# A depthwise convolution on VectorE in the order of the projection pairs, with sample taps as products and sums, and the weight splits moved to VectorE

## What was changed

The weight splits of both projections go from GpSimd to VectorE: four ahead of the normalisation, two after each gated product, six after the low parts of the normalised activations. The prompt taps of the six chunks run as up to two chains that start as their chunks become ready; a gated product is inserted after 12 taps and then after every 13. The sample taps of all eight chunks become products over all 31 taps, followed by reductions; so TensorE and ScalarE no longer handle the samples of chunks 6 and 7. The sum over channels takes the chunks in another order, and ScalarE rounds each SiLU result directly after the next SiLU. Two weight tiles of the second projection fewer are rounded ahead of the convolution's end.

```diff
-CONV_DVE, CONV_PE = ((0, 1), (2, 3), (4, 5)), (6, 7)
+CONV_DVE, CONV_PE = (0, 1, 2, 3, 4, 5), (6, 7)
+FIRST_PACE, PACE = 12, 13
...
+            wprod = sb("wprod", [P, 2, SB, ST, CW], F32, z)
...
                     pe.wait_ge(s_dg, d + 1)
                     T.matmul(PCV[n][:, 0, 0:NP], diag[:, d % NDIAG, :], up[:, k, i:i + NP],
-                             start=(i == 0), stop=(i == CW - 1))
-                    T.matmul(PCV[n][:, 1, 0:NS], diag[:, d % NDIAG, :], us[:, k, :, i:i + ST],
                              start=(i == 0), stop=(i == CW - 1)).then_inc(s_dgu, 1)
             for k in CONV_PE:
                 pe.wait_ge(s_cvp[k], 1)
-            for k in range(KC):
+            pe.wait_ge(s_cvs, 1)
+            order = (0, 1, 2, 3, 6, 7, 4, 5)
+            for k in order:
                 pe.wait_ge(s_cvp[k], 1)
                 for a in range(2):
                     m = T.matmul(PB[0][:, a, 0:HALF], ones, cv[:, k, a * HALF:(a + 1) * HALF],
-                                 start=(k == 0), stop=(k == KC - 1))
+                                 start=(k == order[0]), stop=(k == order[-1]))
             m.then_inc(s_ms, 1)
             for k in range(KC):
                 pe.wait_ge(s_csq, k + 1)
...
             norm(2)
             for i in range(16):
-                if T_PW1 + LOOK + i < T_PW2 + KC:
+                if T_PW1 + LOOK + i < T_PW2 + 2:
                     hi(T_PW1 + LOOK + i)
                 if i % 2:
                     m = i // 2
...
             for n, k in enumerate(CONV_PE):
                 act.wait_ge(s_dgu, CW * (n + 1))
-                ch.done(A.activation(cv[:, k, 0:NP], PCV[n][:, 0, 0:NP], ACT.Identity, bias=pc("bdw", k)))
-                A.activation(cv[:, k, NP:NT], PCV[n][:, 1, 0:NS], ACT.Identity, bias=pc("bdw", k))\
+                A.activation(cv[:, k, 0:NP], PCV[n][:, 0, 0:NP], ACT.Identity, bias=pc("bdw", k))\
                     .then_inc(s_cvp[k], 1)
...
             for k in range(KC):
                 act.wait_ge(s_ln, k + 1)
                 A.activation(cv[:, k, :], cv[:, k, :], ACT.Silu, bias=pc("lnb", k)).then_inc(s_si, 1)
-            for k in range(KC):
-                act.wait_ge(s_si, k + 1)
-                A.activation(hh[:, k, :], cv[:, k, :], ACT.Copy).then_inc(s_hh, 1)
-            for t in range(T_PW1 + LOOK + 16, T_PW2 + KC):
+                if k:
+                    act.wait_ge(s_si, k)
+                    A.activation(hh[:, k - 1, :], cv[:, k - 1, :], ACT.Copy).then_inc(s_hh, 1)
+            act.wait_ge(s_si, KC)
+            A.activation(hh[:, KC - 1, :], cv[:, KC - 1, :], ACT.Copy).then_inc(s_hh, 1)
+            for t in range(T_PW2 + 2, T_PW2 + KC):
                 hi(t)
             act.wait_ge(s_out, 16 * 15)
             for t in range(T_WQ[1], T_WQ[1] + LOOK):
...
             residual(T_OUT, 0)
             retrieval(0)
             experts(0)
+            for t in range(T_PW1, T_PW1 + 4):
+                dve.wait_ge(s_hi, t + 1)
+                V.tensor_tensor(ring_lo[:, ring_slot(t), :], raw[raw_buffer(t)][:],
+                                ring_hi[:, ring_slot(t), :].bitcast(F32), ALU.subtract).then_inc(s_lo, 1)
             norm(2)
             ch.done(V.memset(up[:, :, 0:CW - 1], 0.0))
             dve.wait_ge(s_conv, 16 * KC)
...
-            n_glu = 0
-            for grp in CONV_DVE:
-                while n_glu <= max(grp):
-                    glu(n_glu)
-                    n_glu += 1
-                dve.wait_ge(s_u, 3 * n_glu)
+            def sample_taps():
+
+                w = par[:, PC["wdw"][0]:PC["wdw"][0] + KC * CW].rearrange("p (k i) -> p k i", i=CW)
+                dve.wait_ge(s_u, 3 * KC)
+                for k in range(0, KC, 2):
+                    ch.sync()
+                    for t in range(ST):
+                        ch.done(V.tensor_tensor(wprod[:, :, :, t, :], us[:, k:k + 2, :, t:t + CW],
+                                                w[:, k:k + 2, :].unsqueeze(2).to_broadcast([P, 2, SB, CW]), ALU.mult))
+                    ch.sync()
+                    ch.done(V.tensor_reduce(cv[:, k:k + 2, NP:NT], wprod.rearrange("p k b t i -> p k (b t) i"),
+                                            X, ALU.add))
                 ch.sync()
-                at = {}
-                for i in range(CW):
-                    if i % 7 == 6 and n_glu < KC:
+                V.tensor_tensor(cv[:, :, NP:NT], cv[:, :, NP:NT],
+                                pc("bdw", 0, KC).unsqueeze(2).to_broadcast([P, KC, NS]), ALU.add).then_inc(s_cvs, 1)
+
+            def low(t):
+                dve.wait_ge(s_hi, t + 1)
+                V.tensor_tensor(ring_lo[:, ring_slot(t), :], raw[raw_buffer(t)][:],
+                                ring_hi[:, ring_slot(t), :].bitcast(F32), ALU.subtract).then_inc(s_lo, 1)
+
+            glu(0)
+            for t in range(T_PW1 + 4, T_PW1 + 6):
+                low(t)
+            n_glu, n_tap, next_glu, left = 1, 0, FIRST_PACE, list(CONV_DVE)
+            active, done, at = [], {m: 0 for m in CONV_DVE}, {}
+            sampled = False
+            while left or active:
+                while left and len(active) < 2 and left[0] < n_glu:
+                    active.append(left.pop(0))
+                    dve.wait_ge(s_u, 3 * (active[-1] + 1))
+                if n_glu == KC and not left and not sampled:
+                    sample_taps()
+                    sampled = True
+                for m in list(active):
+                    i = done[m]
+                    w = pc("wdw", CW * m + i)
+                    if i == 0:
+                        tap = V.tensor_scalar(cv[:, m, 0:NP], up[:, m, 0:NP], w, pc("bdw", m), ALU.mult, ALU.add)
+                    else:
+                        dve.wait_ge(s_v, at[m])
+                        tap = V.scalar_tensor_tensor(out=cv[:, m, 0:NP], in0=up[:, m, i:i + NP], scalar=w,
+                                                     in1=cv[:, m, 0:NP], op0=ALU.mult, op1=ALU.add)
+                    done[m] += 1
+                    n_tap += 1
+                    if i == CW - 1:
+                        tap.then_inc(s_cvp[m], 1)
+                        active.remove(m)
+                    else:
+                        ch.done(tap)
+                        at[m] = ch.n
+                    if n_tap >= next_glu and n_glu < KC:
                         glu(n_glu)
+                        for t in range(T_PW1 + 4 + 2 * n_glu, min(T_PW1 + 6 + 2 * n_glu, T_PW2 + 2)):
+                            low(t)
                         n_glu += 1
-                    for m in grp:
-
-                        if i:
-                            dve.wait_ge(s_v, at[m])
-                        for a0, c0 in ((up[:, m, i:i + NP], cv[:, m, 0:NP]),
-                                       (us[:, m, :, i:i + ST], cv[:, m, NP:NT].rearrange("p (b t) -> p b t", b=SB))):
-                            w = pc("wdw", CW * m + i)
-                            if i == 0:
-                                tap = V.tensor_scalar(c0, a0, w, pc("bdw", m), ALU.mult, ALU.add)
-                            else:
-                                tap = V.scalar_tensor_tensor(out=c0, in0=a0, scalar=w, in1=c0,
-                                                            op0=ALU.mult, op1=ALU.add)
-                            if i == CW - 1 and c0.shape != cv[:, m, 0:NP].shape:
-                                tap.then_inc(s_cvp[m], 1)
-                            else:
-                                ch.done(tap)
-                        at[m] = ch.n
+                        next_glu = n_tap + PACE
             dve.wait_ge(s_ms, 1)
 
             ch.step(V.tensor_scalar(tok2(sg[:, 0, :]), both(PB[0]), 1.0 / D, None, ALU.mult))
...
                                        op0=ALU.mult, op1=ALU.mult).then_inc(s_ln, 1)
-            for k in range(KC):
-                dve.wait_ge(s_si, k + 1)
             lo_parts([cv[:, k, :] for k in range(KC)], "ln")
+            for t in range(T_PW2 + 2, T_PW2 + KC):
+                low(t)
             residual(T_PW2, 8)
             retrieval(1)
             experts(1)
...
             for k in range(KC):
                 pool.dma_start(us[:, k, :, 0:CW - 1], convT[k * P:(k + 1) * P]).then_inc(s_conv, 16)
-            lo_run(T_PW1, T_PW2)
-            lo_run(T_PW2, T_PW2 + KC)
             pool.wait_ge(s_res, 9)
             pool.wait_ge(s_out, 16 * 15)
             pool.dma_start(keys[:, :, :], keysT[1]).then_inc(s_keys, 16)
```

More of the change, by code:

```diff
@@ L558, in build @@
         s_cvp = [sem(f"conv_done{k}") for k in range(KC)]
+        s_cvs = sem("sample_conv_done")
         s_ms = sem("mean_sum_done")
```

## The program it belongs to

```python
def conv_mixer(h, buf, conv_w_pw1, conv_b_pw1, conv_w_dw, conv_b_dw, conv_ln_g, conv_ln_b, conv_w_pw2):
    a = h @ conv_w_pw1 + conv_b_pw1
    u = a[..., :D_MODEL] * jax.nn.sigmoid(a[..., D_MODEL:])
    up = jnp.concatenate([buf, u], axis=1)            # 30 earlier tokens, zeros for the prompt
    c = lax.conv_general_dilated(up, conv_w_dw[:, None, :], (1,), 'VALID', ...,
                                 feature_group_count=D_MODEL) + conv_b_dw    # 31 taps per channel
    mu = jnp.mean(c, axis=-1, keepdims=True)
    var = jnp.mean(jnp.square(c - mu), axis=-1, keepdims=True)
    ln = (c - mu) * lax.rsqrt(var + NORM_EPS) * conv_ln_g + conv_ln_b
    y = jax.nn.silu(ln) @ conv_w_pw2
    return y, up[:, -30:]
...
    x = x + m                                          # m: the mixer's output
    x = x + peer(rms_norm(x, norm_ffn_g[l]), ...)
```

## Where the time went without the edit

| what | us |
|---|---|
| median of 3 runs | 3589.23 (3580.22 to 3589.31) |
| the profiled execution: time, span | 3587.87, 3586.0 |
| VectorE busy in the whole span | 2729.1 (76%) |
| last addition to the residual stream ahead of the stage ends | 1855.94 |
| first gated product starts | 1907.28 |
| last gated product starts | 2032.39 |
| last tap on VectorE ends | 2113.18 |
| second projection starts | 2141.09 |
| VectorE waits for sigmoids in this stage | 29.3 |

### Profiler output for the unedited kernel

How to read it: one execution, slowest core, us unless ns; L and a number is a source line. 1 busy time by engine, 2 the same in 40 slices (tenths; PEclk the granted TensorE clock), 3 DMA queues, 4 the chain that set the end, 5 groups by cost and what they waited for, 6 DMA issues and landing times.

```text
span 3586.0 us, 49152 instructions
## 1 busy us (share of the span) xinstructions
PE 3228.0 (90%) x18317; PEld 2944.5 (82%) x18317; DVE 2729.1 (76%) x5442; ACT 1476.1 (41%) x2301; POOL 1188.0 (33%) x766
## 2 busy tenths in 40 slices
PE   5876899988799999999977779988879999999998
PEld 5875788888798888888867648987878888888887
DVE  3425457987788888888857983698887888888887
ACT  3443222687633333333323222158873333333332
POOL 2210321000055545556542102100004555555553
PEclk9987699999899999999989889999989999999999
DMA  3110322444499999999961132144539999999997
GB/s 118 50 57 1 102 64 71 159 142 169 183 373 379 358 364 367 357 365 367 360 198 59 36 20 76 60 137 167 182 116 374 380 364 369 358 364 366 361 361 257
DMA packets 424989, 807.83 MB, mean 225 GB/s; under 512 B 233952, under 2 KB 259104, under 8 KB 421280
## 3 DMA queue, kind: packets, MB, share of 16 engines
q1 hardware_dynamic: 318960, 454.23, 37.6%
q0 software_dynamic: 94560, 344.45, 25.8%
q10 hardware_dynamic: 11232, 6.01, 1.2%
HBM read 729.52 MB, written 76.08 MB: 225 GB/s over the span
## 4 chain that ended last, share of the span: by engine, by line
PE 72%; DVE 15%; ACT 5%; DMA 4%; issue 3%; POOL 0%; SPq 0%; DVEq 0%; ACTq 0%; POOLq 0%
PE bank L866 29%; PE bank L854 21%; PE bank L615 13%; DVE cv L1882 4%; PE bank L837 2%; DMA gate_matrix<-stage 2%; DVE ring L1578 1%; DVE oh L1569 1%; DVE oh L1564 1%; PE bank L603 1%; ACT oh L1063 1%; DMA units_ahead<-ga 1%; ACT dist L1058 1%; PE bank L749 1%; DVE pick L1517 1%
## 5 line engine op out<-in xcount | busy, mean ns | idle before, releaser
L854 PE MATMUL bank<-hh,ring 128*128 128x384 f32 x4096 | 1102.8, 342 | 25.6 <-ACT ga L1098 16.1
L1578 DVE TENSOR_TENSOR ring<-raw,ring 128x1024 fp32r<-128x1024 f32 x506 | 618.0, 1223 | 281.8 <-ACT ring L1009 280.9
L866 PE MATMUL bank<-ring,wh 128*128 128x512 f32 x3072 | 828.5, 392 | 0.0
L1930 POOL DMA_INDIRECT rows<-in_utab,gidx x320 | 450.1, 1406 | 1128.4 <-ACT stage L1136 703.4
L854 PEld LDWEIGHTS bank<-hh,ring 128*128 128x128 f32 x4096 | 753.8, 191 | 36.6 <-issue 13.0
L1009 ACT ACTIVATE ring<-raw 128x1024 fp32r<-128x1024 f32 x598 | 622.9, 1054 | 219.6 <-DMA raw<-in_stream 100.9
L854 PE MATMUL bank<-hl,ring 128*128 128x384 f32 x2048 | 692.6, 338 | 0.0
L866 PEld LDWEIGHTS bank<-ring,wh 128*128 128x128 f32 x3072 | 574.8, 188 | 110.8
L1930 POOL DMA_INDIRECT rows<-in_vtab,gidx x320 | 492.4, 1539 | 367.1 <-DVE acc L1618 314.3
L615 PE MATMUL bank<-hh,ring 128*128 128x272 f32 x2752 | 494.7, 299 | 83.1 <-DVE hl L1409 44.2
L1098 ACT ACTIVATE ga<-bank 128x384 f32<-128x384 f32 x256 | 124.4, 486 | 959.9 <-PE bank L854 948.2
(11 more groups left out here) (300 smaller groups left out, 3060.3 us busy)
## 6 DMA issues: line engine op xcount, KB each, us to landing
raw<-in_stream SPq DMA_DIRECT2D x342, 512.0 KB, 5.4
raw<-in_vtab SPq DMA_DIRECT2D x256, 512.0 KB, 7.8
gate_matrix<-stage SPq DMA_DIRECT2D x24, 2048.0 KB, 10.1
gt<-gate_matrix SPq DMA_DIRECT2D x256, 192.0 KB, 9.6
units_ahead<-ga SPq DMA_DIRECT2D x96, 192.0 KB, 4.1
gv<-units_ahead SPq DMA_DIRECT2D x96, 192.0 KB, 8.7
rows<-in_utab,gidx POOLq DMA_INDIRECT x320, 8.1
rows<-in_vtab,gidx POOLq DMA_INDIRECT x320, 7.8
```

The costliest lines, as they stand in the source:

```text
L854: m = T.matmul(PB[1][:, (e + 1) % 2, 0:ND], w[:, ring_slot(t), k * P:(k + 1) * P], h[:, k, 0:ND], start=(k == 0 and i == 0), stop=(k == KC ...
L866: m = T.matmul(psum[c][:, a, :], w[:, v_n % WSLOT, c * P:(c + 1) * P], v[:, ring_slot(t), 512 * a:512 * a + 512], start=(v_n == 0 and i == ...
L1578: V.tensor_tensor(ring_lo[:, ring_slot(t), :], raw[raw_buffer(t)][:], ring_hi[:, ring_slot(t), :].bitcast(F32), ALU.subtract).then_inc(s_l ...
L1930: nc.gpsimd.indirect_dma_start(out=rows[:, g % ROW_SLOTS, :], out_offset=None, in_=vtab if is_v else utab, in_offset=bass.IndirectOffsetOn ...
```

## Expected

The prediction took VectorE, with its waits for projection pairs, to set the end between the first gated product and the last tap. Its terms, -8 - 9 - 4 - 1.5 + 10.5 = -12, gave about 3577 us, range 3565 to 3589.

## On the chip

Run time stayed within half a per cent, down by 0.42%.

| | us | runs |
|---|---|---|
| before, median | 3585.07 (3580.22 to 3589.31) | 7 |
| after, median | 3570.84 (3563.52 to 3576.74) | 7 |
| after to before, ratio | 0.9958, 95% interval 0.9944 to 0.9971 | |
| profiled execution: time, span | 3576.74, 3574.9 | 1 |

The kernel became faster by 0.42% by the ratio, about 15 us; the medians lie 14.2 us apart. The profiled execution reached the stage 6.1 us later than the one before (1862.07 us for the end of the last addition, 1855.94 before), in a part of the program that the change leaves alone; so the stage is compared by durations within it.

A forecast was written before the change was run, and what follows sets the result against it.

The forecast's parts named there:

- The head: Before the first gated product: splits moved from GpSimd, behind its cache loads, to VectorE save 8 us of 9.9.
- The step that took off part of the gain for the contention with the cache loads: At the head: weight loads now meet the cache loads, so only 8 us of the 9.9 was counted.
- The stretch from the first product to the last tap: VectorE's list becomes 172 us, about 25 us of waiting stays; the stage goes from 205.9 to 197 us, 9 less.
- The sums and the rounding: After the last tap: sums wait for one chunk, not four, 5.66 to about 1.5 us, 4 less; interleaved roundings 1.5.
- The second projection: Six splits ahead of the first residual addition make TensorE wait about 9 us, plus 1.5 at lower clock: 10.5 more.
- The way to slower: Sample products and reductions take 40 us instead of 20, early load gains nothing: +16, about 3605 us; slower 0.09.

## Review

### Why the prediction was right, and where it was not

The forecast was 3577 us, 12 us less, within 3565 to 3589; the measured change is 0.42%, about 15 us, to 3570.84. The direction and the loss at the second projection were foreseen, and the size came near, in part by luck: in the traces the stage is 17.4 us shorter and not 12, one term was mis-sized by 7 us, and the forecast did not see which part of the change paid.

The main cause of the gain is that VectorE no longer delivers the gated products late to TensorE. TensorE waited 30.9 us for seven products before and 13.6 after, and 13.6 is what sigmoid and product need by themselves; the 17.3 us between are the bulk of the 20.6 by which the time from the first product to the last fell, from 125.1 to 104.5 us. The other 3.3 us are TensorE's projection pairs: two of the seven ran at a granted clock of 1.00 before and four after; that the change brought this is not shown. The other stretches together got 3 us longer, which leaves the stage 17.4 us shorter. With the new order kept and the two other parts undone that stretch takes 111.7 us; with the old order and the two other parts kept, 107.5.

- **The head (from the last addition ahead of the stage to the first gated product), forecast 8 us less: 8.5.** GpSimd's splits, the subtractions that give the low parts of the weight tiles, stood behind its cache loads. With VectorE doing them the last addition is followed by the first product after 42.8 us, where it was 51.3; with all splits back on GpSimd it is 51.2. The step that took off part of the gain for the contention with the cache loads was right in kind: the weight load took 6.47 us instead of 4.86, with the DMA engines' busy share at 0.98 instead of 0.44.
- **The stretch from the first product to the last tap, forecast 205.9 to 197: 189.9.** This is the step that failed in size. The forecast gave VectorE a list of 172 us and 25 of waiting. The list was about right, 169.1 us: the sample block, estimated at 20 us, took 19.3, and from the last product the remaining work took 85.4 us, where 197 less seven turns of 15.8 leaves 86. The waiting was 20.8 us, as the time of a projection pair was put too long. The forecast took 13.9 us of TensorE for all, 15.8 with sigmoid and product. Four of the seven took 12.35, at a granted clock of 1.00 instead of 0.89: four times 1.5 is 6 of the 7 us that were missing. Before the change, too, two of the seven pairs had taken 12.3 us at 1.00.
- **The sums and the rounding, forecast 5.5 less: 2.6.** The last sums fell from 5.66 to 2.19 us, nearly as forecast, but the next ones, over the squares, rose from 7.62 to 9.99. TensorE had waited 16.4 and 7.9 us for the last two chunks. Its granted clock was then 0.50, the lower of its two levels (1.2 GHz), in the last sums and 0.76 in those over the squares, where it was 0.74 and 1.00 before. The forecast had the lower clock only at the second projection.
- **The second projection, forecast 10.5 more: 9.7.** The six splits ahead of the first residual addition held TensorE for 7.2 us ahead of the third tile, where 9 were forecast, two rounds of load, rounding and split as foreseen; the other 2.5 us, at a lower granted clock (0.90 against 0.97 over the whole projection), had been put at 1.5. With the splits on GpSimd the projection took 50.5 us, as before, and the wait was gone.
- **What the sum hid.** The forecast added up one list for VectorE and called the result a gain of the list. The runs take it apart. The samples as products and sums bring nothing while the splits are on VectorE: with one tap each again, the stretch between the products stays at 104.8 us, and the work behind the last product falls from 85.4 to 81.9, so that the kernel took 3566.21 us. The splits on VectorE gain 8.4 us at the head and lose 9.0 at the second projection: with all of them on GpSimd the kernel took 3565.16 us. From the first product to the last, in the new order, the kernel without both takes 111.7 us, with either one or both 104.5 to 104.8: each is a relief only where the other is missing. What the order brings and what the shorter list brings overlap.
- **The way to slower** did not occur: products and reductions over strided and broadcast operands took 0.61 us per product of 496 elements and 2.22 us per reduction of 1984, no slower than a plain tap by their size.

A step that the forecast lacked altogether: GpSimd's splits made VectorE stand. Before, two taps took 2.91 and 2.38 us while GpSimd did two splits in 5.19 us, and this lengthened its list in the turns in which the products were late. In the new order, with the sample taps left in the chains, taking the splits from GpSimd cut the late time from 4.3 to 0.4 us; in the old order this was not tried by itself. On VectorE a split adds 1.13 us to its list (two in 2.26, start to next start); on GpSimd it added about 2.1 (13 taps in 12.96 instead of 8.70 us, for two splits).

This is where the luck lies. At the forecast's own prices (186 prompt taps of 0.66 us, 186 sample taps of 0.17, 9 us of gated products) VectorE's list before the change is 163 us; with the 21.3 us that it waited between the products that makes 185 of the measured 205.9. The other 21 us had no cause in the forecast. They fit the twelve splits that GpSimd did beside taps, an estimate of 25 us at 2.1 each. By its prices alone the list was to grow, from 163 to 172 us; the forecast found a gain because the measured 205.9 us held those 21, which the change did remove.

### What to carry to other kernels

When one engine feeds another in turns, compare per turn the feeder's list with the consumer's own time, and look at the longest gap between two deliveries in program order; once the list is shorter than the turn, every further saving in it only becomes waiting: only a saving behind the last delivery counts, and work that fits into the waits ahead of it costs nothing. A helper engine that is idle is not free of charge: see what the main engine's instructions last while the helper runs. And a split that is put ahead of an addition in program order makes whoever needs that addition wait for the split's loads as well.

### What the runs showed of the hardware that was not expected

- VectorE's taps stood still while GpSimd ran a subtraction: in the changed kernel with all splits back on GpSimd, beside two splits of 5.18 us together, two taps took 2.78 and 2.61 us, about one GpSimd instruction each, and the eleven that followed took 7.37 us, 0.67 each. The trace agrees with the Trainium skill, page "SBUF — State Buffer", section "SBUF: two separate sides", by which GpSimd, and VectorE where it runs in a two-port mode or reads two inputs from SBUF beside a GpSimd instruction that reads SBUF, take a shared pair of ports exclusively, for a whole instruction.
- The same subtraction of 1024 elements took GpSimd 2394 ns and VectorE 1223 ns on average in the kernel after, 1.96 times as long. The Trainium skill, page "GPSIMD Engine Reference", section "3.1 Elementwise — side-by-side cycle accounting", has the same ratio, 1.96, for an fp32 addition of 2048 elements, and the trace agrees.
- TensorE's granted clock did not follow the length of the pause: after waits of 1.94 to 1.97 us a projection pair took 13.86 us in some turns and 12.35 in others. The short ones ran at a granted clock of 1.00 throughout, the upper of its two levels (2.4 GHz); the long ones at both levels, 0.89 on average. Two turns after the change, by stretches (window: us, busy us and instructions of PE, PEld, DVE, ACT, POOL, then the granted clock, DMA share, GB/s):

```profile
1920.00:1935.00 15.00, 13.21 (x93) 13.22 (x94) 11.71 (x18) 2.72 (x3) 0.00 (x0) 0.89 0.21 72
...
1951.00:1965.00 14.00, 12.33 (x96) 12.11 (x96) 11.79 (x18) 11.96 (x35) 0.00 (x0) 1.00 0.22 76
```

- A prompt tap that waits for the tap just before it starts every 0.79 us; with another chain's tap between them one starts every 0.66 us. The chain of waits after shows the single chain at the end of the convolution:

```profile
2085.35 0.76 DVE cv L1909
2086.11 0.03 issue
2086.14 0.76 DVE cv L1909
2086.90 0.02 issue
2086.92 0.76 DVE cv L1909
```
